# Opening of the state-space stage: modulation products on TensorE, one Sin pass for the rotation factors

**Trace summary.** One profiled execution on the slowest core, in us unless ns is written; L12 is line 12 of the kernel. 1 busy time (PEld: TensorE's weight loads), 2 busy tenths in 40 slices (PEclk: granted clock), 3 DMA queues, 4 the chain that ended last, 5 costly groups with the idle time before them and its releaser, 6 DMA issues.

```text
span 2907.3 us, 34342 instructions
## 1 busy us (share of the span) xinstructions
PE 2670.1 (92%) x14272; PEld 2176.6 (75%) x14272; DVE 1528.7 (53%) x2076; ACT 1006.1 (35%) x1318; POOL 152.3 (5%) x138
## 2 busy tenths in 40 slices
PE   1389899998998999989999999899998899899996
PEld 0356688887887888868888888688886787688885
DVE  7796645555545333265555555644336555744335
ACT  1243322223323222245554554323223544323221
POOL 3391000000000000000000000000000000000000
PEclk7689999999999999999999999999999898999998
DMA  4214354551232222222222222032221211122220
GB/s 178 73 45 182 123 196 174 206 193 65 89 129 78 97 87 105 83 78 90 66 78 76 66 78 97 31 115 101 102 87 51 73 59 58 63 111 102 102 87 29
DMA packets 43527, 283.60 MB, mean 98 GB/s; under 512 B 5985, under 2 KB 6113, under 8 KB 16754
## 3 DMA queue, kind: packets, MB, share of 16 engines
q1 hardware_dynamic: 38018, 243.15, 23.5%
q0 software_dynamic: 5360, 38.31, 3.5%
HBM read 279.35 MB, written 2.10 MB: 97 GB/s over the span
## 4 chain that ended last, share of the span: by engine, by line
PE 84%; DVE 11%; ACT 3%; issue 1%; DMA 0%; SPq 0%; DVEq 0%; ACTq 0%
PE PS L529 21%; PE PS L530 21%; PE PS L531 21%; PE PS L622 4%; PE PS L624 3%; PE PS L623 3%; DVE raw L1213 1%; PE PS L703 1%; PE PS L643 1%; PE PS L644 1%; PE PS L645 1%; PE PS L691 1%; DVE Wl L1192 1%; PE PS L683 1%; PE PS L680 1%
## 5 line engine op out<-in xcount | busy, mean ns | idle before, releaser
L529 PE MATMUL PS<-Hl,Wh 128*128 128x512 f32 x1536 | 609.6, 397 | 43.9 <-DVE Hl L1524 23.7
L530 PE MATMUL PS<-Hh,Wl 128*128 128x512 f32 x1536 | 605.5, 394 | 0.0
L531 PE MATMUL PS<-Hh,Wh 128*128 128x512 f32 x1536 | 604.6, 394 | 0.0
L863 ACT CAST Wh<-raw 128x2048 fp32r<-128x2048 f32 (+2 forms) x182 | 320.6, 1810 | 412.9 <-PE PS L531 403.5
L529 PE MATMUL PS<-Gl,Wh 128*128 128x512 f32 x1152 | 456.9, 397 | 0.0
L531 PE MATMUL PS<-Gh,Wh 128*128 128x512 f32 x1152 | 455.8, 396 | 0.0
L530 PE MATMUL PS<-Gh,Wl 128*128 128x512 f32 x1152 | 455.7, 396 | 0.0
L1192 DVE TENSOR_TENSOR Wl<-raw,Wh 128x2048 fp32r<-128x2048 f32 (+2 forms) x182 | 387.6, 2171 | 82.1 <-ACT Wh L863 82.1
L529 PEld LDWEIGHTS PS<-Hl,Wh 128*128 128x128 f32 x1536 | 293.3, 191 | 111.6 <-issue 50.3
L530 PEld LDWEIGHTS PS<-Hh,Wl 128*128 128x128 f32 x1536 | 293.4, 191 | 62.4 <-issue 1.5
L531 PEld LDWEIGHTS PS<-Hh,Wh 128*128 128x128 f32 x1536 | 292.9, 191 | 61.7
(11 more groups left out here) (384 smaller groups left out, 3325.6 us busy)
## 6 DMA issues: line engine op xcount, KB each, us to landing
raw<-wstream SPq DMA_DIRECT2D x156, 1024.0 KB, 5.2
raw<-wstream SPq DMA_DIRECT2D x64, 768.0 KB, 4.4
adab<-adaw POOLq DMA_DIRECT2D x36, 1024.0 KB, 5.4
raw<-adaw SPq DMA_DIRECT2D x12, 1024.0 KB, 4.9
raw<-wstream SPq DMA_DIRECT2D x12, 512.0 KB, 4.3
X<-xT SPq DMA_DIRECT2D x1, 2048.0 KB, 10.0
XU<-xU SPq DMA_DIRECT2D x1, 2048.0 KB, 18.4
yT<-X SPq DMA_DIRECT2D x1, 2048.0 KB, 6.3
```

Of the source, the lines that this page charges most:

```text
L529: mm(o, Wh[:, s, c0:c0 + P], xl[:, k, :], start=k == 0, stop=False)
L530: mm(o, Wl[:, s, c0:c0 + P], xh[:, k, :], start=False, stop=False)
L531: last = mm(o, Wh[:, s, c0:c0 + P], xh[:, k, :], start=False, stop=k == kt - 1)
L863: nc.scalar.copy(w_high(p, h, widths[h]), raw[:, h, 0:widths[h]]).then_inc(split_h, 1)
```

**Old kernel.**

| | us |
|---|---|
| median of 3 (range) | 2911.93 (2907.32 to 2916.4) |
| the profiled execution | 2909.12 |
| its span | 2907.3 |
| TensorE busy | 2670.1 (92%) |
| VectorE busy | 1528.7 (53%) |
| ScalarE busy | 1006.1 (35%) |
| GpSimd busy | 152.3 (5%) |
| mean granted TensorE clock | 0.958 |

**Task.**

```python
c_act = jax.nn.silu(c)
mods = c_act @ w_ada[i] + b_ada[i]            # (1, 1024) @ (1024, 6144)
sh1, sc1, g1, sh2, sc2, g2 = split(mods, 6)
h = modulate(rms_norm(x, norm1_g[i]), sh1, sc1)
# s5_mixer
lr = minimum(a_re, -1e-4); li = a_im; dt = exp(log_step)[:, None]
mag = exp(lr * dt)
abr, abi = mag * cos(li * dt), mag * sin(li * dt)
den = lr * lr + li * li
qr = ((abr - 1.0) * lr + abi * li) / den
qi = (abi * lr - (abr - 1.0) * li) / den
...                                            # scan over the sequence, y = Re(C state) + D u
```

**Modification.**

- The eight loads of the first norm's modulation are laid out with the contraction along the partitions (`adap`). TensorE multiplies each 128 by 128 block by one column of the activated vector `cs`: 16 products a load, summed over eight blocks in PSUM bank 3. Four of the loads have buffers of their own (`ada_land`), four share `raw`. Loads 8 to 11 stay on VectorE.
- The parameters `S5A` are loaded first, then X; VectorE waits for `S5A` alone, other engines for what they use.
- The angles times 8, 16, ..., 256 are reduced together, and one Sin pass with one half-angle pass gives all seven factors, in PSUM; the squarings and `PW` are gone.
- A doubling of `CS` is four instructions, two of them of double width with a product in PSUM, instead of seven; the last doubling comes after `ab`, in two halves, ahead of the first tile's states.
- `RHO` is filled by ScalarE, and the `Rn` steps stand between the doublings.

```diff
@@ -341,24 +351,36 @@
 
         @block.sync
         def _(sp):
-            for dst, src in ((cst[:, 0:3 * P], consts[:, :]), (c_act[:, :], cT), (S5A[:, :, :], s5a), (BC[:, :, :, :], s5bc),
-                             (BM[:, :], hmask[:, 4 * P + T:4 * P + T + 64]), (NRM[:, :, :], norms),
-                             (bada_s[:, :], bada[:, 0:48]), (S5D[:, :], s5d), (GS[:, :, :], gsel), (JS[:, :, :], jsel)):
+            sp.dma_start(S5A[:, :, :], s5a).then_inc(s5a_in, 16)
+            sp.dma_start(X[:, :, :], xT).then_inc(x_in, 16)
+            sp.dma_start(cs[:, :], cC).then_inc(c_in, 16)
+            sp.dma_start(c_act[:, :], cT).then_inc(c_in, 16)
+            sp.dma_start(cst[:, 0:3 * P], consts[:, :]).then_inc(cst_in, 16)
+            for a in range(2):
+                sp.dma_start(raw[:, a, :], adap[a]).then_inc(raw_in[a], 16)
+            sp.dma_start(BC[:, :, :, :], s5bc).then_inc(consts_in, 16)
+            for i in range(4):
+                sp.dma_start(ada_land[i][:, :], adap[2 + i]).then_inc(land_in[i], 16)
+            for dst, src in ((BM[:, :], hmask[:, 4 * P + T:4 * P + T + 64]), (NRM[:, :, :], norms), (bada_s[:, :], bada[:, 0:48]),
+                             (S5D[:, :], s5d), (GS[:, :, :], gsel), (JS[:, :, :], jsel)):
                 sp.dma_start(dst, src).then_inc(consts_in, 16)
-            sp.dma_start(X[:, :, :], xT).then_inc(x_in, 16)
-            for a in range(2):
-                sp.dma_start(raw[:, a, :], adaw[a]).then_inc(raw_in[a], 16)
+            for a in range(6, N_ADA_PE):
+                sp.wait_ge(ada_pe, a - 5)
+                sp.dma_start(raw[:, a % 2, :], adap[a]).then_inc(raw_in[a % 2], 16)
             sp.dma_start(XU[:, :, :], xU).then_inc(xu_in, 16)
-            for a in range(2, N_ADA_S5):
-                sp.wait_ge(ada_used, a - 1)
-                sp.dma_start(raw[:, a % 2, :], adaw[a]).then_inc(raw_in[a % 2], 16)
+            for a in range(N_ADA_PE, N_ADA_S5):
+                if a < N_ADA_PE + 2:
+                    sp.wait_ge(ada_pe, a - 1)
+                else:
+                    sp.wait_ge(ada_used, a - N_ADA_PE - 1)
+                sp.dma_start(raw[:, a % 2, :], adaw[a - N_ADA_PE]).then_inc(raw_in[a % 2], 16)
             for dst, src in ((LNP[:, :, :], lnp), (CW[:, :, :], convw), (HG[:, :], hgn), (LB[:, 0:2, :], lbl)):
                 sp.dma_start(dst, src).then_inc(late_in, 16)
 
             def load(p, widths):
                 for h in range(2):
                     if isinstance(p, int) and p == 0:
-                        sp.wait_ge(ada_used, N_ADA_S5 - 1 + h)
+                        sp.wait_ge(ada_used, N_ADA_S5 - N_ADA_PE - 1 + h)
                     else:
                         sp.wait_ge(split_l, 2 * p - 1 + h)
                     sp.dma_start(raw[:, h, 0:widths[h]], wstream[p][:, h * HALF:h * HALF + widths[h]]).then_inc(raw_in[h], 16)
...
 
-            pe.wait_ge(consts_in, 160)
+            pe.wait_ge(cst_in, 16)
             for k in range(KT):
                 pe.wait_ge(nm_sq, k + 1)
                 mm(PS[:, 7, :], ones_d, sq[:, k % 2, :], start=k == 0, stop=k == KT - 1).then_inc(nm_mm, 1)
+            pe.wait_ge(s5_s["cact"], 1)
+            for a in range(N_ADA_PE):
+
+                if 2 <= a < 6:
+                    pe.wait_ge(land_in[a - 2], 16)
+                    w = ada_land[a - 2][:, :]
+                else:
+                    pe.wait_ge(raw_in[a % 2], 16 if a < 2 else 32)
+                    w = raw[:, a % 2, :]
+                for m in range(2):
+                    for k in range(KT):
+                        last = mm(PS[:, 3, 2 * a + m:2 * a + m + 1], w[:, m * D + k * P:m * D + k * P + P], cs[:, k:k + 1], start=k == 0, stop=k == KT - 1)
+                last.then_inc(ada_pe, 1)
+            pe.wait_ge(consts_in, 16 * 7)
             pe.wait_ge(s5_s["ab"], 1)
             for g8 in range(8):
...
 
 
-            act.wait_ge(consts_in, 160)
+            act.wait_ge(c_in, 32)
+            A(cs[:, :], cs[:, :], ACT.Silu).then_inc(s5_s["cact"], 1)
             A(c_act[:, :], c_act[:, :], ACT.Silu).then_inc(s5_s["cact"], 1)
-            nc.scalar.mul(nC[:, :, :, :], BC[:, 2:4, :, :], -1.0).then_inc(s5_s["nc"], 1)
-            act.wait_ge(s5_s["prm_v"], 1)
-            A(prm[:, 10, :], prm[:, 9, :], ACT.Sin).then_inc(s5_s["prm_a"], 1)
-            A(prm[:, 11, :], prm[:, 9, :], ACT.Sin, scale=0.5).then_inc(s5_s["prm_a"], 1)
             act.wait_ge(x_in, 16)
             squares(0)
+            nc.scalar.preload_act_table(ACT.Sin)
+            act.wait_ge(s5_s["prm_v"], 1)
+            A(PS[:, 0, 0:224], PH[:, :, :].rearrange("p k i -> p (k i)"), ACT.Sin).then_inc(s5_s["prm_a"], 1)
+            A(SH[:, :, :], PH[:, :, :], ACT.Sin, scale=0.5).then_inc(s5_s["prm_a"], 1)
             act.wait_ge(nm_v, 1)
             o.link(A(yv[:, :], yg[:, :], ACT.Ln))
             A(u_s[:, 0, :], yv[:, :], ACT.Exp, scale=-0.5).then_inc(nm_r0, 1)
+            act.wait_ge(consts_in, 16 * 7)
+            nc.scalar.mul(nC[:, :, :, :], BC[:, 2:4, :, :], -1.0).then_inc(s5_s["nc"], 1)
...
 
-            dve.wait_ge(consts_in, 160)
+            dve.wait_ge(s5a_in, 16)
             pr = [prm[:, i, :] for i in range(24)]
 
             def ada(a):
 
-                dve.wait_ge(raw_in[a % 2], 16 * (a // 2 + 1))
+                dve.wait_ge(raw_in[a % 2], 16 * (a // 2 - 1))
                 for m in range(2):
                     w = raw[:, a % 2, m * D:(m + 1) * D]
...
             c1, c2 = 6.28125, 2 * math.pi - 6.28125
             c2h = float(np.float32(np.round(c2 * 2 ** 20) / 2 ** 20))
-            link(STT(pr[6], pr[5], -c1, pr[4], ALU.mult, ALU.add))
-            link(STT(pr[6], pr[5], -c2h, pr[6], ALU.mult, ALU.add))
-            link(STT(pr[6], pr[5], -(c2 - c2h), pr[6], ALU.mult, ALU.add))
-            link(TS(pr[6], pr[6], 3.1415925, -3.1415925, ALU.min, ALU.max))
-            TS(pr[9], pr[6], 1.0, None, ALU.mult).then_inc(s5_s["prm_v"], 1)
-            ada(1)
+
+            def reduce_angle(dst, n, x):
+                link(STT(dst, n, -c1, x, ALU.mult, ALU.add))
+                link(STT(dst, n, -c2h, dst, ALU.mult, ALU.add))
+                link(STT(dst, n, -(c2 - c2h), dst, ALU.mult, ALU.add))
+            reduce_angle(pr[6], pr[5], pr[4])
+            step(TS(PH[:, 0, :], pr[6], 3.1415925, -3.1415925, ALU.min, ALU.max))
+            for k in range(1, 7):
+
+                step(TS(PH[:, k, :], pr[6], float(2 ** (k + 2)), None, ALU.mult))
+            sync()
+            turns, angles = prm[:, 12:18, :], PH[:, 1:7, :]
+            link(TS(turns, angles, 1.0 / (2 * math.pi), 12582912.0, ALU.mult, ALU.add))
+            link(TS(turns, turns, -12582912.0, None, ALU.add))
+            reduce_angle(angles, turns, angles)
+            TS(angles, angles, 3.1415925, -3.1415925, ALU.min, ALU.max).then_inc(s5_s["prm_v"], 1)
+            step(TT(pr[17], lr, lr, ALU.mult))
+            link(TT(pr[18], li, li, ALU.mult))
+            link(TT(pr[17], pr[17], pr[18], ALU.add))
+            link(V_.reciprocal(pr[17], pr[17]))
+            link(TT(pr[12], pr[3], pr[3], ALU.mult))
+            link(TT(pr[12], pr[12], pr[12], ALU.mult))
+            TT(pr[12], pr[12], pr[12], ALU.mult).then_inc(s5_s["prm_v"], 1)
+            step(V_.memset(RHO[:, :, 0:1], 0.0))
+            step(V_.memset(CS[:, 0, :, 0:1], 1.0))
+            step(V_.memset(Xin[:, :, :, 0:1], 0.0))
+            link(V_.memset(CS[:, 1, :, 0:1], 0.0))
+            step(V_.memset(Kf[:, :, :], 0.0))
+            dve.wait_ge(nm_mm, 8)
+            TS(yg[:, :], PS[:, 7, :], RMS_EPS, None, ALU.add).then_inc(nm_v, 1)
             dve.wait_ge(s5_s["prm_a"], 2)
-            sin, cos = pr[10], pr[7]
-            link(TT(pr[7], pr[11], pr[11], ALU.mult))
-            link(TS(cos, pr[7], -2.0, 1.0, ALU.mult, ALU.add))
+
+            rot_s = PS[:, 0, 0:448].rearrange("p (x k i) -> p x k i", x=2, k=7)
+            sin, cos = rot_s[:, 0, 0, :], rot_s[:, 1, 0, :]
+            link(TT(SH[:, :, :], SH[:, :, :], SH[:, :, :], ALU.mult))
+            link(TS(rot_s[:, 1], SH[:, :, :], -2.0, 1.0, ALU.mult, ALU.add))
             ar, ai = AP_[:, 0, :, :], AP_[:, 1, :, :]
...
             for lo, n in ((1, 1), (1, 2), (1, 4)):
 
                 cmul(ar[:, n + 1:2 * n + 1, :], ai[:, n + 1:2 * n + 1, :], ar[:, 1:n + 1, :], ai[:, 1:n + 1, :],
-                     rep(ar[:, n, :], n), rep(ai[:, n, :], n), prm[:, 12:12 + n, :], prm[:, 16:16 + n, :])
+                     rep(ar[:, n, :], n), rep(ai[:, n, :], n), prm[:, 16:16 + n, :], prm[:, 20:20 + n, :])
             cmul(QP[:, 0, 1:8, :], QP[:, 1, 1:8, :], ar[:, 1:8, :], ai[:, 1:8, :], rep(QP[:, 0, 0, :], 7), rep(QP[:, 1, 0, :], 7),
                  etmp[:, 0, 0:7, 0:2, :].rearrange("p m a h -> p m (a h)"), etmp[:, 1, 0:7, 0:2, :].rearrange("p m a h -> p m (a h)"))
             dve.sem_inc(s5_s["tab"], 1)
-            ada(2)
-            ada(3)
-
-            step(V_.tensor_copy(tw[:, 0, :], cos))
-            link(V_.tensor_copy(tw[:, 1, :], sin))
```

(101 more changed lines are left out.)

**Predicted.** VectorE alone was taken to bound the opening until about 106 us, TensorE's products afterwards until 74 us: 32 us less, the last doubling outgrowing its gap by 1 to 2 us, 31 to 34 us left; 2878 us, range 2848 to 2888 us.

**Outcome.** The edit saved 1.0% of the run time.

The changed kernel takes 2882.95 us (median of four, 2878.63 to 2886.39) against 2911.39 us, a ratio of 0.9898 with a 95% interval of 0.9884 to 0.9912: 28.4 us less. The profiled executions took 2878.63 us against 2909.12 us, their spans are 2876.8 against 2907.3 us. The gain is made in the opening, the first 82 us of the changed kernel; what is lost of it again comes later.

What follows compares the result with a forecast made beforehand.

Steps and rivals of the forecast that it cites:

- The product chain mostly at half clock, done near 74 us: Opening, TensorE: 128 modulation products end last, mostly at half clock with the first pairs at full, done near 74 us.
- began the products near 20 us: Opening, TensorE: X lands at about 9 us, the squares take 9.31 us, so the modulation products begin near 20 us.
- priced a pair of weight load and product at 0.224 us: Modulation products on TensorE: 0.224 us a pair at granted clock 0.50, 57 us in all, or 29 us at full clock.
- its loads would be there before: Opening: the loads, 14 MB at some 400 GB/s, are there before the products end near 74 us.
- The time with full clock, about 2853 us: Modulation products on TensorE: if the clock stays full, the vectors come at 49 us and the time is about 2853 us.
- VectorE's own chain done at 43 us: Opening, VectorE: its new chain up to the modulation vectors takes until about 43 us, so TensorE ends last.
- 31 to 34 us left: Whole time: gain left from 106 less 74, 32 us, with the last doubling outgrowing its gap by 1 to 2 us.
- the last doubling outgrows its gap by 1 to 2 us: Rotation table on VectorE: the last doubling, moved into the gap behind the row factors, exceeds it by 1 to 2 us.
- The product that costs what a pair of the 512-column squares does, 0.58 us: Modulation products: a one-column product costs 0.58 us, TensorE needs 149 us, kernel about 2975 us; slower overall was given 0.03.

**Why the prediction was right.**

**Main cause.** Before, VectorE carried nearly everything up to the modulation vectors alone, and the step of TensorE behind them, the selection, started at 106.22 us. Now VectorE starts earlier with less to do, TensorE forms the modulation products beside it, and the selection starts at 72.47 us, 33.75 us earlier. The 28.4 us of the whole time (2911.39 to 2882.95 us) are this, less what came back behind it. What now ends last is the chain of products on TensorE, from 22.1 to 71.7 us, while VectorE waits 25.2 us: leaving out half of the products brought the vectors to 47.6 us and the kernel to 2854.98 us (ratio 0.9792 against 0.9898).

**No single replaced part carries the gain.** With the products back on VectorE, and the rest of the change kept, the ratio was 0.9905, with the squarings back in place of the one Sin pass 0.9889, the change itself 0.9898; with both back it was 0.9931. The start of the paired weight products behind the stage says the same without the noise of the 2660 us that follow: 246.23 us before, 214.11 us with the change, 215.79 us and 213.33 us with one part back, 224.23 us with both. Each of the two parts alone is covered by the other engine's chain; only together they add some 10 us. The larger part, 22 of the 32 us, is what remains with both undone. No run took it apart, but most of it can be read from the profiles. VectorE's first instruction, before and after, starts 9.1 us earlier:

```profile
11.65 0.18 DVE L1237 TENSOR_SCALAR prm<-S5A 128x32 f32<-128x32 f32 x1 [11.65 <-DMA JS<-jsel]
```

```profile
2.52 0.18 DVE L1278 TENSOR_SCALAR prm<-S5A 128x32 f32<-128x32 f32 x1 [2.52 <-DMA S5A<-s5a]
```

The largest doubling of the rotation table took 7.9 us ahead of the vectors before, from the first to the end of the second of these lines, and is now taken behind them, in 7.4 us in place of a wait of 5.96 us:

```profile
86.65 1.22 DVE L1266 TENSOR_TENSOR Kf<-CS,PW 128x1024 f32<-128x1024 f32 x1
...
93.84 0.69 DVE L1272 COPY CS<-Kf 128x1024 f32<-128x1024 f32 x1
```

The eight loads on VectorE took 18.4 us with both parts back, as they came after GpSimd was done, and 22.5 us before. These three make 21.1 of the 23.2 us by which the vectors came earlier in that run.

**What the squarings had cost.** Most of their 21 us was not their own work. While GpSimd formed its matrices, two or three of the five passes of a squaring, over 32 values each, took 0.98 to 1.35 us; the last squaring, after GpSimd had stopped at 67.2 us, took 0.19 us for each of these and 0.75 us in all, where the others took about 2.5 us. From the timeline of VectorE in the kernel before:

```profile
66.24 0.98 DVE L1312 TENSOR_TENSOR PW<-prm 128x32 f32<-128x32 f32 x1
...
67.78 0.19 DVE L1312 TENSOR_TENSOR PW<-prm 128x32 f32<-128x32 f32 x1
```

**The product chain mostly at half clock, done near 74 us: held.** It ended at 71.7 us. The forecast began the products near 20 us and priced a pair of weight load and product at 0.224 us; they began at 22.1 us, as the squares waited for ScalarE, which first needs the condition vector that lands behind X at 10.6 us, and a pair cost 0.214 us at a granted clock of 0.50, with the products of the first 5 us at full clock. That its loads would be there before was right too: TensorE was busy for 49.68 of the 50 us from 22 to 72 us. The Trainium skill, "TensorE: Matmul & The Clock Gate", Part 1, says that the clock has two settings, 1.2 and 2.4 GHz, chosen by how busy the array has been of late; the trace agrees on the two levels. Between 30 and 72 us TensorE was busy for 41.68 of 42 us and stood at 0.50, though, and with 128 columns in place of one, and no less busy, it stood at 1.00; the measurement decides, and by it busy time alone does not tell the clock of this stretch.

**The time with full clock, about 2853 us: held.** When each product moved 128 columns past the same weights in place of one, the clock stayed full, the vectors came at 51.2 us where 49 us was named, and the kernel took 2857.18 us beside 2915.79 us (ratio 0.9806, which is 2855 us beside 2911.39 us).

**VectorE's own chain done at 43 us: too short, and without effect.** It was done at 46.6 us. The squares it waits for ended 2 us late, and three passes over 512 values that took 0.69 us before took 1.40 to 1.64 us beside GpSimd, 2.4 us in all. The 25.2 us of waiting swallow this.

**31 to 34 us left: a sum that does not follow, and too large.** The forecast took 74 from 106 us, which is 32 us, and said that the last doubling outgrows its gap by 1 to 2 us. That is a loss, so its own terms leave 30 to 31 us, about 2881 us; the 2878 us that it named lie 34 us below the 2911.93 us it went from, as if the doubling were a gain. The 2853 us for full clock have the same turn: 106 less 49 is 57 us, which with the loss is about 2856 us. What was measured is 33.75 us at the selection, because the products ended 2.3 us earlier than forecast, and 32.4 us at the first states, as the last doubling did cost 1.4 us. Nothing was allowed for behind them: the last filter of the stage took 7.34 instead of 5.70 us at a lower granted clock (0.81 in the 18 us up to 214 us, 0.89 in the 16 us up to 246 us before), which leaves 32.1 us at the paired products; another 1.6 us went in the rest, which leaves 30.5 us of span, and the medians differ by 28.4 us. Those last 2 us are within the spread of single runs (2878.6 to 2886.4 us). That the corrected sum comes within 2 us of the measured 2882.95 us is in part luck, as the early end of the products and the losses behind the opening nearly cancel.

**The product that costs what a pair of the 512-column squares does, 0.58 us: did not come.** A one-column pair cost 0.214 us at a granted clock of 0.50. There the weight loads followed one another without a gap (41.59 of 42 us, 195 of them), which points to the weight load as what sets the pace; no run separates it from the product.

**What to carry to other kernels.**

When work moves to an idle engine, price both chains and take the later one: all that is saved on the earlier chain beyond it is unseen. Here either of two parts of the change could be taken out at no loss that the times show. When you add up such a forecast, write behind each term whether it shortens or lengthens the time. Price small products by the granted clock in which rows of equally small ones ran, and put a table step that only a later stage needs into the wait in front of that stage. Start each engine behind its own first operand, not behind all constants.

**What the runs showed of the hardware.**

- A product moving one column past a 128 by 128 block of fp32 weights took 0.214 us for each pair of weight load and product; one moving 128 columns took 0.113 us. The narrow ones ran at a granted clock of 0.50, the wide ones at 1.00, both with TensorE busy without a gap.
- VectorE beside GpSimd: with the modulation products back on VectorE, a pass over 1024 values with both tensors in SBUF took 2.11 to 2.40 us while GpSimd worked and 1.22 us from 67.96 us on, just after it stopped at 66.9 us. GpSimd was slowed as well: there its matrices lasted to 66.9 us, with the change to 59.1 us. With half of the products, passes over 512 values took 1.58 to 1.73 us instead of 0.69 to 0.75 us; in the kernel before, passes over 32 values took 0.98 to 1.35 us instead of 0.19 us. A product of 1024 values with one operand in PSUM took 1.22 us beside a busy GpSimd. The Trainium skill, "SBUF — State Buffer", section "Who interferes with whom", has the same split: an instruction of VectorE with two SBUF inputs contends with a GpSimd instruction that reads SBUF, one with at most one SBUF input does not. These numbers agree, and so the doublings that work from PSUM are not slowed beside GpSimd.
